# Prompt attention in 256-query blocks of two heads with V stationary

### What is the reference?

```python
def block(args):
    i, qi, ci = args
    s = jnp.einsum('bqhd,bkhd->bhqk', qi, k, preferred_element_type=jnp.float32) * scale
    s = s + ci[:, :, :, None] - cT[:, :, None, :]
    qpos = i * Q_BLOCK + jnp.arange(Q_BLOCK)
    s = jnp.where(kpos[None, :] <= qpos[:, None], s, -jnp.inf)
    pr = jax.nn.softmax(s, axis=-1)
    return jnp.einsum('bhqk,bkhd->bqhd', pr.astype(v.dtype), v)
```

### Which lines change?

Each staged q and k is split into a high part in fp32r (ScalarE) and a low part (GpSimd), stored in four scratches. The scores are two fp32r matmuls: one contracts 128 rows (q high with k low and q high with k high), the other 66 rows (q low with k high, and the two parts of c against ones). The mask is added by a third matmul. Tiles alternate between the two heads of a pair, the longest first. GpSimd normalises the probabilities before their transpose. The copies out of PSUM are shared between ScalarE and VectorE. V is the stationary operand for 256 queries, and the two heads write partitions 0 to 63 and 64 to 127 of one PSUM tile, so that the output needs no transpose. The loops over the pairs are unrolled. The loads of the first K pages of the sample stage wait for the end of the attention, and the first two units of the output weights are loaded, and split, within the sample stage.

```diff
+        q_hi = nc.dram_tensor("q_hi", (D, SEQ), F32).ap()
+        q_lo = nc.dram_tensor("q_lo", (D, SEQ), F32).ap()
+        k_hi_scr = nc.dram_tensor("k_hi_scr", (D, SEQ), F32).ap()
+        k_lo_scr = nc.dram_tensor("k_lo_scr", (D, SEQ), F32).ap()
+        c_scr = nc.dram_tensor("c_scr", (2, H, SEQ), F32).ap()
...
+        NBLOCKS = C * NT // 2
...
+        def tile(g):
+            i, t = g // NTAU, g % NTAU
+            return i, t % 2, NT - 1 - t // 2
+        def uses(g):
+            qt = tile(g)[2]
+            return (True, True) if qt >= 4 else (g % 2 == 0, g % 2 == 1)
...
+        def portions(n):
+            kts = list(range(2 * block_of(n)[1] + 2))
+            a, e = (len(kts) + 1) // 3, (2 * len(kts) + 1) // 3
+            return [kts[0:a], kts[a:e], kts[e:]]
...
+            def pair(scr, i, cols):
+                return scr[P * i:P * i + P, cols].rearrange("(h p) t -> p h t", p=DH)
+            def load_queries(i, c0, signal):
+                cols = slice(c0, c0 + QW)
+                sp.dma_start(qa[0:DH, :, cols].bitcast(F32), pair(q_hi, i, cols)).then_inc(signal, 16)
+                sp.dma_start(qa[DH:P, :, cols].bitcast(F32), pair(q_hi, i, cols)).then_inc(signal, 16)
+                sp.dma_start(qb[0:DH, :, cols].bitcast(F32), pair(q_lo, i, cols)).then_inc(signal, 16)
...
+            load_queries(0, SEQ - QW, a_up)
+            load_top(0, HALF)
+            load_top(0, SEQ - QW)
+            load_keys(0)
+            load_queries(0, HALF, a_mid)
+            load_lower(0)
+            load_keys(1)
+            for i in range(1, C):
+                sp.wait_ge(a_sc, NTAU * (i - 1) + 4)
+                load_queries(i, SEQ - QW, a_up)
+                load_top(i, SEQ - QW)
+                sp.wait_ge(a_sc, NTAU * (i - 1) + 8)
+                load_top(i, HALF)
+                load_queries(i, HALF, a_mid)
+                sp.wait_ge(a_sc, NTAU * i)
+                load_lower(i)
+                if i + 1 < C:
+                    load_keys(i + 1)
...
-            for s in range(2):
-                sp.wait_ge(kt_st[s], 16 * C // 2)
+            sp.wait_ge(a_pv, NBLOCKS)
             for n in range(4):
                 load_k(n)
...
+            def staged_lows(q):
+                for s in range(2):
+                    pool.wait_ge(w_hi, q * 2 + (s + 3))
+                    nc.gpsimd.tensor_tensor(wlo[:, s, :], wraw[:, s, :], whi[:, s, :].bitcast(F32),
+                                            ALU.subtract).then_inc(w_lo, 1)
+                    pool.wait_ge(qk_hi, q * 2 + (s + 1 - 2 * Q_ATTN_IN))
+                    nc.gpsimd.tensor_tensor(stl[:, s, :], stg[:, s, 0:SEQ], sth[:, s, :].bitcast(F32),
+                                            ALU.subtract).then_inc(qk_lo, 1)
...
+            for g in range(TILES):
+                i, h, qt = tile(g)
+                pool.wait_ge(a_rec, g + 1)
+                probs = pr[:, g % 4, 0:(qt + 1) * P]
+                nc.gpsimd.tensor_scalar(probs, probs, rden[:, g % NTAU:g % NTAU + 1], None, ALU.mult).then_inc(a_nrm, 1)
...
+            def prompt_scores(g):
+                i, h, qt = tile(g)
+                t = g % NTAU
+                if t == 0:
+                    pe.wait_ge(a_up, 176 * (i + 1))
+                    pe.wait_ge(a_key[i % 2], 64 * (i // 2 + 1))
+                if t == 4:
+                    pe.wait_ge(a_mid, 48 * (i + 1))
+                if t == 8:
+                    pe.wait_ge(a_low, 96 * (i + 1))
+                past(pe, a_exp, g - 1)
+                nk = (qt + 1) * P
+                q1, q2 = qa[:, h, qt * P:(qt + 1) * P], qb[:, h, qt * P:(qt + 1) * P]
+                for k0 in range(0, nk, HALF):
+                    n = min(nk - k0, HALF)
+                    out = PS[:, 2 * (g % 2) + k0 // HALF, 0:n]
+                    k1, k2 = (kau[:, h, 0:n], kbu[:, h, 0:n]) if k0 else (kal[:, i % 2, h, 0:n], kbl[:, i % 2, h, 0:n])
+                    last = k0 + n == nk
+                    nc.tensor.matmul(out, q1, k1, start=True, stop=False)
+                    nc.tensor.matmul(out, q2, k2, start=False, stop=not last)
+                m = nc.tensor.matmul(PS[:, 2 * (g % 2) + qt // 4, (qt % 4) * P:(qt % 4 + 1) * P], identr[:, :],
+                                     cmaskr[:, :], start=False, stop=True)
+                m.then_inc(a_sc, 1)
+            def probs_tr(g):
+                i, h, qt = tile(g)
+                pe.wait_ge(a_nrm, g + 1)
+                if uses(g)[0]:
+                    past(pe, a_pta, NA[g])
+                if uses(g)[1]:
+                    past(pe, a_ptd, ND[g])
+                for kb in range(qt + 1):
+                    bank = 4 + kb // 4 if qt >= 4 else 4 + g % 2
+                    m = nc.tensor.transpose(PS[:, bank, (kb % 4) * P:(kb % 4 + 1) * P],
+                                            pr[:, g % 4, kb * P:(kb + 1) * P], ident[:, :])
+                    if kb in (3, qt):
+                        m.then_inc(a_tra if bank == 4 else a_trd, 1)
+            def prompt_values(n, part):
+                i, bn = block_of(n)
+                if part == 0:
+                    pe.wait_ge(a_pta, NA[4 * n + 4])
+                    pe.wait_ge(a_ptd, ND[4 * n + 4])
+                    past(pe, o_ev, n - 1)
+                for kt in portions(n)[part]:
+                    c0 = P if kt == 2 * bn + 1 else 0
+                    for h in range(2):
+                        m = nc.tensor.matmul(PS[DH * h:DH * h + DH, 6 + n % 2, c0:QW],
+                                             Vt[:, kt, (2 * i + h) * DH:(2 * i + h + 1) * DH],
+                                             block_probs(n)[:, h, kt, c0:QW], start=(kt == 0),
+                                             stop=(kt == 2 * bn + 1), skip_group_check=True)
+                if part == 2:
+                    m.then_inc(a_pv, 1)
+            for g in range(TILES + 6):
+                if g < TILES:
+                    prompt_scores(g)
+                if g >= 7:
+                    n, part = divmod(g - 7, 4)
+                    if part < 3:
+                        prompt_values(n, part)
+                if 3 <= g < TILES + 3:
+                    probs_tr(g - 3)
...
+            def store_staged(q, s, hi, lo, q0):
+                u = (q - Q_ATTN_IN) * 2 + s
+                past(act, stg_st[s], (q - Q_ATTN_IN) * 32)
                 act.wait_ge(ev[s], seen(s, q, NB - 1))
+                nc.scalar.activation(sth[:, s, :], stg[:, s, 0:SEQ], ACT.Copy).then_inc(qk_hi, 1)
+                rows = ds(q * (2 * P) + (s * P - q0 * 2 * P), P)
+                act.wait_ge(qk_hi, u + 1)
                 act.nop(nofuse=True)
-                act.dma_start(scr[ds(q * (2 * P) + (s * P - q0 * 2 * P), P), :], stg[:, s, 0:SEQ]
-                              ).then_inc(stg_st[s], 16)
-            with act.Fori(Q_ATTN_IN, QK) as q:
+                act.dma_start(hi[rows, :], sth[:, s, :].bitcast(F32)).then_inc(stg_st[s], 16)
+                act.wait_ge(qk_lo, u + 1)
+                act.nop(nofuse=True)
+                act.dma_start(lo[rows, :], stl[:, s, :].bitcast(F32)).then_inc(stg_st[s], 16)
...
+            def probs_out(g):
+                i, h, qt = tile(g)
+                act.wait_ge(a_tra, NA[g] + 1)
+                past(act, a_pv, g // 4 - 1)
+                kb = min(qt + 1, 4)
+                nc.scalar.activation(block_probs(g // 4)[:, h, 0:kb, (qt % 2) * P:(qt % 2 + 1) * P],
+                                     PS[:, 4, 0:kb * P].rearrange("p (k q) -> p k q", q=P), ACT.Copy).then_inc(a_pta, 1)
+            def prompt_exp(g):
+                i, h, qt = tile(g)
+                nk = (qt + 1) * P
+                act.wait_ge(a_max, g + 1)
+                if g >= 4:
+                    if uses(g - 4)[1]:
+                        act.wait_ge(a_trd, ND[g - 4] + 1)
+                    else:
+                        act.wait_ge(a_tra, NA[g - 4] + 1)
+                t = g % NTAU
+                nc.scalar.activation(pr[:, g % 4, 0:nk], banks(2 * (g % 2), nk), ACT.Exp,
+                                     bias=nmx[:, t:t + 1], accum_out=den[:, t:t + 1]).then_inc(a_exp, 1)
+            act.wait_ge(cb_st, 16 * NREQ)
+            act.wait_ge(out_st, 16 * 3)
+            for s in range(2):
+                act.wait_ge(kt_st[s], 16 * C // 2)
+            for g in range(TILES + 3):
+                if g >= 3 and uses(g - 3)[0]:
+                    probs_out(g - 3)
+                if g < TILES:
+                    prompt_exp(g)
...
-                    diag = banks(2 * (t % 2), (qt + 1) * P)[:, qt * P:(qt + 1) * P]
-                    nc.vector.tensor_tensor(diag, diag, cmask[:, :], ALU.add).then_inc(a_mk, 1)
...
+            def prompt_max(g):
+                i, h, qt = tile(g)
+                t = g % NTAU
+                dve.wait_ge(a_sc, g + 1)
+                nc.vector.tensor_reduce(nmx[:, t:t + 1], banks(2 * (g % 2), (qt + 1) * P), AX.X, ALU.max,
+                                        negate=True).then_inc(a_max, 1)
```

(198 more changed lines are left out.)

68 lines of the change are left out of this document (32 added, 36 removed).

### Where does the old version spend its time?

How to read it: one execution, slowest core, us unless ns; L and a number is a source line. 1 busy time by engine, 2 the same in 40 slices (tenths; PEclk the granted TensorE clock), 3 DMA queues, 4 the chain that set the end, 5 groups by cost and what they waited for, 6 DMA issues and landing times.

```text
span 3212.6 us, 49548 instructions
## 1 busy us (share of the span) xinstructions
PE 2889.5 (90%) x18658; PEld 2679.4 (83%) x18658; DVE 1095.0 (34%) x1876; ACT 927.3 (29%) x1533; POOL 783.4 (24%) x378
## 2 busy tenths in 40 slices
PE   5787698999999999899999999788889999999997
PEld 4787487999999999799977777555789999999997
DVE  6899635111111112511124555434351111111114
ACT  4555533211112112311124454322232211111113
POOL 2899423222122212311100000000022221222221
PEclk8888799999999999999978999999899999999999
DMA  3110011111111111224212011499311111111111
GB/s 95 32 34 26 27 40 33 42 43 46 39 53 38 48 46 34 65 75 127 64 33 75 20 27 46 139 309 310 113 33 46 36 51 42 41 52 32 54 36 71
DMA packets 243438, 206.66 MB, mean 64 GB/s; under 512 B 18189, under 2 KB 218893, under 8 KB 243077
## 3 DMA queue, kind: packets, MB, share of 16 engines
q1 hardware_dynamic: 229895, 184.56, 18.9%
q10 hardware_dynamic: 13453, 20.90, 2.0%
HBM read 183.16 MB, written 23.13 MB: 64 GB/s over the span
## 4 chain that ended last, share of the span: by engine, by line
PE 52%; issue 31%; POOL 8%; DVE 6%; ACT 2%; DMA 1%; DVEq 0%; ACTq 0%; SPq 0%; POOLq 0%
PE PS L659 17%; PE PS L661 17%; PE PS L660 17%; POOL yp L615 7%; DVE tm L1517 2%; POOL wlo L592 1%; DVE rs L1496 1%; DMA xin<-in_x_prompt 1%; DVE hlo L1559 1%; PE PS L786 0%; DVE xlo L1502 0%; ACT prods L1230 0%; ACT tm L1272 0%; ACT xhi L1128 0%; DVE u L1611 0%
## 5 line engine op out<-in xcount | busy, mean ns | idle before, releaser
L659 PE MATMUL PS<-xhi,whi 128*128 128x352 f32 x3456 | 1144.5, 331 | 132.1 <-DVE u L1611 46.0
L661 PE MATMUL PS<-xlo,whi 128*128 128x352 f32 x3456 | 1121.6, 325 | 0.0
L660 PE MATMUL PS<-xhi,wlo 128*128 128x352 f32 x3456 | 1121.3, 324 | 0.0
L592 POOL TENSOR_TENSOR wlo<-wraw,whi 128x1024 fp32r<-128x1024 f32 x208 | 498.4, 2397 | 1839.2 <-ACT whi L1117 1839.2
L659 PEld LDWEIGHTS PS<-xhi,whi 128*128 128x128 f32 x3456 | 657.7, 190 | 176.7 <-DVE u L1611 55.7
L660 PEld LDWEIGHTS PS<-xhi,wlo 128*128 128x128 f32 x3456 | 660.6, 191 | 0.0
L661 PEld LDWEIGHTS PS<-xlo,whi 128*128 128x128 f32 x3456 | 658.8, 191 | 0.0
L1117 ACT ACTIVATE whi<-wraw 128x1024 fp32r<-128x1024 f32 x208 | 218.9, 1052 | 594.2 <-PE PS L661 565.8
L1554 DVE TENSOR_TENSOR ht<-PS,ht 128x352 f32<-128x352 f32 x132 | 69.1, 525 | 906.3 <-PE PS L661 902.3
L659 PE MATMUL PS<-hhi,whi 128*128 128x352 f32 x1056 | 341.2, 323 | 8.8 <-issue 8.8
L660 PE MATMUL PS<-hhi,wlo 128*128 128x352 f32 x1056 | 338.7, 321 | 0.0
(11 more groups left out here) (184 smaller groups left out, 2424.3 us busy)
## 6 DMA issues: line engine op xcount, KB each, us to landing
wraw<-in_ffn_w_gu SPq DMA_DIRECT2D x88, 512.0 KB, 3.8
kr<-in_cache_k SPq DMA_DIRECT2D x64, 512.0 KB, 8.2
vr<-in_cache_v SPq DMA_DIRECT2D x64, 512.0 KB, 9.4
wraw<-in_ffn_w_down SPq DMA_DIRECT2D x32, 384.0 KB, 3.4
wraw<-in_attn_w_in SPq DMA_DIRECT2D x24, 512.0 KB, 4.0
wraw<-in_ffn_w_down SPq DMA_DIRECT2D x32, 320.0 KB, 3.2
wraw<-in_conv_w_in SPq DMA_DIRECT2D x16, 512.0 KB, 4.1
wraw<-in_conv_w_out SPq DMA_DIRECT2D x8, 512.0 KB, 4.1
```

The costliest lines, as they stand in the source:

```text
L592: nc.gpsimd.tensor_tensor(wlo[:, s, :], wraw[:, s, :], whi[:, s, :].bitcast(F32), ALU.subtract).then_inc(w_lo, 1)
L659: nc.tensor.matmul(out, wh, hi[:, k, blk(b)], start=(k == 0), stop=False)
L660: nc.tensor.matmul(out, wl, hi[:, k, blk(b)], start=False, stop=False)
L661: m = nc.tensor.matmul(out, wh, lo[:, k, blk(b)], start=False, stop=(k == kc - 1))
```

### How long did it take before?

| what | value |
|---|---|
| median of three runs | 3246.99 us (3209.05 to 3280.55) |
| profiled execution, its own time | 3214.41 us |
| profiled execution, span | 3212.6 us |
| TensorE busy | 2889.5 us (90%) |
| VectorE busy | 1095.0 us (34%) |
| ScalarE busy | 927.3 us (29%) |
| GpSimd busy | 783.4 us (24%) |
| DMA | 206.66 MB, mean 64 GB/s |

### Faster or slower?

The edit saved 2.4% of the run time.

| what | before | after |
|---|---|---|
| median of four runs | 3228.02 us (3200.71 to 3280.55) | 3138.39 us (3131.95 to 3140.28) |
| profiled execution, span | 3212.6 us | 3130.2 us |
| TensorE busy | 2889.5 us | 2777.9 us |
| VectorE busy | 1095.0 us | 1058.4 us |
| ScalarE busy | 927.3 us | 909.3 us |

The ratio of the times is 0.9758, with a 95% interval of 0.9718 to 0.9797: faster by 2.4%. It leaves disturbed runs out, so it is not the ratio of the two medians.

What follows compares the result with a forecast made beforehand. TensorE was taken to bound the prompt attention, busy 357 of 382 us. Saving 50 + 62 = 112 us and adding 20 of waits gave 265, a gain of 117; less 17, 100 us: 3145 us, range 3080 to 3210.

Steps and rivals of the forecast that it cites:

- Values with V stationary, two heads side by side: Prompt attention: two heads write different halves of the output partitions and run side by side, values fall from 125 to 62 us.
- Scores in fp32r: Prompt attention: two fp32r matmuls for each block plus the mask matmuls take about 75 us, instead of 125 in f32.
- Taking the saved work from the stage's busy time: Prompt attention: 112 us leave TensorE's busy 357, about 245 remain; with waits the stage takes 265, a gain of 117.
- 20 us of waits: Prompt attention: TensorE's waits, added to its 245 us of work, bring the stage to 265 us.
- The normalisation on GpSimd: Prompt attention: GpSimd takes 2.4 us for 1,024 columns, 172 us in all, under TensorE's 245.
- The start: Start of the attention: more staged loads cost about 6 us.
- Lost elsewhere: Added costs, 17 us in sum: more staged loads at the start and K pages no longer loaded ahead.
- the K pages: End of attention: four pages of 0.5 MB, no longer loaded ahead, and their latency cost about 11 us.

### Why was the prediction right, and where its terms were off?

The kernel became faster because TensorE has less to do in each pair of heads of the prompt attention, where it set the pace before and sets it after. A pair takes 34.22 instead of 44.98 us, and TensorE waits in it for 3.7 us after and 3.3 before. Eight pairs give 86 us; the opening of the attention gives most of another 11, and the stages around it take back 15. That makes the 82 us by which the span fell. With both heads' values sent to one half of the output partitions a pair took 6.83 us more and the span was 57.4 us longer again; with the scores in one f32 matmul of the high parts it was 3.32 and 34.5 us. The other parts of the change, the mask as a matmul, the order of the tiles and the shared copies, were not put back one by one.

**Values with V stationary, two heads side by side: right, a smaller size.** The forecast was that the product of the probabilities with V falls from 125 to 62 us, since the two heads write different halves of the output partitions. It fell from 15.4 to 9.65 us a pair, 123 to 77 us in all. With both heads sent to the same half, and only the copy of the result changed with it, a pair took 6.83 us more. The Trainium skill, "TensorEngine Tiling (Array Packing)", section "When to Use Tiling", has a swap of stationary and streaming operand plus 2x column tiling where the free dimension of the streaming operand is 64. This trace agrees: the same eight instructions took 1.87 us in one half and 1.01 us in two, a factor of 1.85. What was mis-sized is the overhead: 256 columns of f32 at the forecast's 1.69 ns would be 0.43 us for a tile of 128 keys, and the trace has 0.505 for two heads together.

**Scores in fp32r: right, and the term most mis-sized.** The forecast was that scores and mask take 75 us instead of 125. By the timeline they fell from 137 to 103 us: 34 instead of 50. The 125 us came from a misread row of the timeline before, f32 scores of 1.30 us taken for 768 columns. That row is the last of the scores, and the last transposes show its length, five blocks of 128 keys, so 640 columns:

```profile
2034.69 0.77 PE L907 MATMUL PS<-ident,pr 128*128 128x128 f32 x5 [0.17 <-ACT pr L1394]
```

From start to start the row takes 1.13 us, 1.77 ns a column instead of 1.69, and over a whole pair the f32 scores take 1.86. On the other side, an fp32r matmul of 512 columns follows the last after 0.24 us, near the rate that the forecast took from the projections (0.16 us for 352 columns), but the short ones do not scale: two matmuls of 128 columns and the mask take 0.37 us (0.15, 0.11 and 0.11) where that rate gives 0.18. The mask matmuls alone cost 2.85 us a pair, 23 us in all, where the same rate gives 7 of the 75. With the scores back in one f32 matmul of the high parts a pair took 3.32 us more.

**Taking the saved work from the stage's busy time: the wrong base.** The forecast took the 112 us that the values and scores were to save from the 357 us for which TensorE was busy in the stage before, and added 20 us of waits: 245 and 20, 265 in all. The attention took 289.8 us. TensorE was busy for about 248 of them (7.3 in the opening and 241.2 behind it), but that it came so near 245 is luck: two errors met there. The work of a pair fell from 41.7 to 30.5 us (the pair less its waits of 3.3 and 3.7), 89 us in eight pairs and not 112. The rest of the fall in busy time came from the opening: before, TensorE ran 60 us at a granted clock of 0.50, the level of 1.2 GHz, where its instructions take up to twice as long (eight transposes 1.71 us from start to start instead of 0.93). These are windows of before, the opening and the rest:

```profile
core 0: us, PE busy (x) PEld busy (x) DVE busy (x) ACT busy (x) POOL busy (x), PEclk, DMA share, GB/s
1652.00:1712.00 60.00, 58.10 (x187) 42.90 (x188) 19.61 (x52) 17.95 (x40) 0.00 (x0) 0.50 0.06 18
1712.00:2040.00 328.00, 303.46 (x1987) 236.43 (x1987) 179.93 (x477) 163.79 (x346) 0.58 (x1) 1.00 0.14 41
```

After, the clock was back at 1.00 by 1685 us, 23 us after the first scores. The prediction read only the mean of the stage, 0.92, and missed this.

**The normalisation on GpSimd: right that it does not set the pace, low in size.** The forecast put it at 172 us, under TensorE's time; it took 219 us, and GpSimd is busy 27 us of a pair of 34. With only 128 columns of each tile left for it a pair fell by 2.1 us, to 32.1. TensorE's waits of all kinds, forecast at 20 us for the stage, are 3.7 us a pair, 30 us in eight pairs, and 13 us more in the opening.

**The start: mis-sized, and for another reason.** 6 us were forecast, for more staged loads. After, TensorE scored two tiles and then stood for 13 us, because VectorE's first maximum (nmx) waits for eight stores of a table that only the sample stage reads (total us, times, longest us):

```profile
DVE nmx L1882 <- DMA cb_scr<-cbT: 13.0, 1, 13.0
```

With that wait moved seven tiles later the attention took 279 instead of 290 us. What the attention takes beside its eight pairs still came out shorter than before (16.0 against 27.3 us). That fits the granted clock, which was low for 60 us before and for 24 us, 13 of them idle, after; no run shows that it is the cause.

**Lost elsewhere: near in sum, by luck.** 17 us were forecast, 6 for the start and 11 for the K pages, which are no longer loaded ahead. The stages around the attention lost 15: 4.9 behind it, where the pages are loaded, and 10.7 in the projections, which the forecast did not have, less a net 0.6 in what remains. Neither was tried alone. In the projections TensorE's waits at the gate projection, the sample keys and the gate table grew, as the rows of its waits after show (total us, times, longest us), against 3.7, 1.5 and 1.9 us before:

```profile
PE PS L903 <- DVE wfs L1818: 7.2, 1, 7.2
PE PS L943 <- ACT ktok L1421: 4.9, 1, 4.9
PE PS L922 <- DVE clo L1858: 3.3, 1, 3.3
```

That is 8.3 of the 10.7 us. ScalarE, which prepares the gate weights (wfs), stood 4.4 us for the new low part on GpSimd.

So the gain was forecast at 100 us and came to 82 by the spans. The time, 3145 forecast and 3138 measured, is nearer than that by luck, since the forecast started from a median of 3247 us and the profiled execution of before took 3214.

### What carries over to other kernels?

Price a stage by one repetition in its steady part, from the distance of two like instructions, and the opening by itself; a busy time summed over both mixes two clocks. Where a head has 64 columns, let two heads write the two halves of the output partitions in adjacent matmuls: giving that up cost 57 us here. A small matmul that replaces a vector operation is not free: the 128 mask matmuls took 23 us of the engine that sets the pace. Read the length of a row before taking a rate from it.

### What did the runs show of the hardware that was not expected?

TensorE's granted clock can stay at 0.50 for long under work: 60 us in before at 58 us busy, and 53 and some 80 us in two kernels that are before with unread matmuls put into idle stretches of the opening. In the second of these it fell after a wait of 0.83 us, and not after like waits in other pairs. With the fp32r scores of after it was back at 1685 us, with f32 scores in the same kernel at about 1693 us. What decides between them was not tried.

GpSimd's multiplication of 1,024 f32 columns by a scalar of each partition took 2.84 us, more than its subtraction of two such tensors, 2.39 us.
